# Rank-to-index selection of a product-key router, rewritten in bf16 with ScalarE spreading the indices

## The chip, the cores and the metric

The kernel runs on one core of a Trainium2 chip. Its time is the device time of one execution in microseconds. The core has five engines with an instruction stream of their own (TensorE, VectorE, ScalarE, GpSimd and SyncE, which starts most transfers); they meet only through semaphores.

## What is computed

One step of a decoder layer over 592 tokens (16 meta tokens, 512 of a prompt, 8 sequences of 8): two token mixers side by side, a projection, then a mixture of 16384 experts with product keys. The change lies in the routing of that last part:

```python
v1, i1 = lax.top_k(s1, PEER_TOPK)          # 16 of 128 keys, for each of 8 heads
v2, i2 = lax.top_k(s2, PEER_TOPK)
cand = (v1[..., :, None] + v2[..., None, :]).reshape(n_tok, PEER_HEADS, 256)
sc, ci = lax.top_k(cand, PEER_TOPK)        # 16 of the 256 pairs
e = (jnp.take_along_axis(i1, ci // PEER_TOPK, axis=-1) * PEER_NKEYS
     + jnp.take_along_axis(i2, ci % PEER_TOPK, axis=-1))
gate = jax.nn.softmax(sc, axis=-1)
```

`ci // 16` and `ci % 16` are ranks (0 to 15) in the two sorted lists; the two `take_along_axis` turn them into key indices (0 to 127). Each token's output is then the sum over its 128 chosen experts of `gate * gelu(u[e] . t) * v[e]`.

## The kernel before

**The stages.** The mixers come first, up to about 533 us. Then TensorE computes the hidden values of all 16384 experts for all tokens as 128 *first products* (n = 0 to 127, 128 experts each), in f32 split into a high and a low part. Four products make a *quad*; after every second product an *own product* (L950) does the same two blocks for the last 128 tokens. From about 1370 us on the 128 *second products* (L1025) multiply the gated hidden values by `v`.

**A first product's inputs.** SyncE loads block n of `u` into one of four ring slots. ScalarE copies it to the high part (`split_u`, L1217), and VectorE subtracts to get the low part (`split_u`, L1652); for n = 0 to 7 GpSimd does this. TensorE waits for the low part of block n before product n (`wait_u_low`), and for the gelu of block n - 2, which frees its bank. The gelu (L1239) and that of the own product (L1245) are ScalarE's.

**The routing runs beside the first products.** It goes over five tiles of up to 128 tokens (`TILES`). For tile i, VectorE waits for the scores (`score_copied`), sorts per head with `top16`, casts the key indices to f32 (L1681), subtracts the maximum (`sm_arg`), splits the place of each pair into two ranks (`j16`, `f16`), and for each of the two sides compares the ranks with 0 to 15 (`is_equal`, L1692), multiplies by the indices head by head (L1696) and sums over the 16 places (L1698). Then it forms the gates and the addresses, with which GpSimd scatters the gates of tiles 0 to 2 into DRAM, 384 indirect transfers (L1886). ScalarE waits for all of them before it loads gates for the second products (`wait_gates_added`, L1320).

**The order on VectorE is written out by hand.** In tiles 1 to 4 the helper `after(us)` stands behind each piece of routing work. It adds its argument to a count, and while the count is at least `PITCH` = 6.0 it issues the next low split and adds 1.3 - 6.0:

```python
next_split, worked = [POOL_SPLITS], [0.0]          # POOL_SPLITS = 8
def after(us):
    worked[0] += us
    while worked[0] >= PITCH:
        split_u(next_split[0])
        next_split[0] += 1
        worked[0] += 1.3 - PITCH
```

**The order on ScalarE.** `quad(q)` does the four gelus, the two gelus of own products and the high parts three and four blocks ahead. For tile i ScalarE runs `quad(route_quad(i))` and, for i >= 1, one quad more; then it waits for `sm_arg`, does the Exp of the softmax (L1285) and copies the next tile's scores out of PSUM (L1268). `route_quad(i)` is 0, 2, 6, 10 and 14 for the five tiles, so this work of tiles 1 to 4 stands behind the products up to 15, 31, 47 and 63. TensorE has its scores(i + 1) behind quad `route_quad(i)`.

`link(ins)` lets VectorE wait for its own instruction. `bc(ap, axis, n)` repeats an operand n times along a new axis. The functions that the diff touches follow.

Of the kernel before, what the change touches and what calls it, by code (L numbers as in the profile page):

```python
# [19 lines left out]
BF16 = mybir.dt.bfloat16  # L20
U32 = mybir.dt.uint32
ALU = mybir.AluOpType
ACT = mybir.ActivationFunctionType
AX = mybir.AxisListType


P = 128
# [52 lines left out]
def peer_rows(i):  # L80

    return TBK if i == TILES - 1 else min(P, TA - P * i)
# [7 lines left out]
def route_quad(i):  # L90
    return 0 if i == 0 else FIRST_QUADS + ROUTE_QUADS * (i - 1)
# [52 lines left out]
def bc(ap, axis, n):  # L144

    ap = ap.unsqueeze(axis)
    shape = list(ap.shape)
    shape[axis] = n
    return ap.broadcast_to(shape)


def build(nc, d, o):

    base = ExitStack()
    with base:
# [3 lines left out]
        def sb(stack, name, shape, dt=F32):  # L159
            return stack.enter_context(nc.sbuf_tensor(name, shape, dt))  # L160
# [19 lines left out]
        def cc(name, r=P):  # L180
            a, b = CONST_AT[name]
            return cst[0:r, a:b]
# [7 lines left out]
        def row_select(r):  # L190
# [92 lines left out]
        v16 = sb(rt2, "v16", [P, 3, PH, TOPK])  # L283
        i16 = sb(rt2, "i16", [P, 3, PH, TOPK], U32)
        j16 = sb(rt2, "j16", [P, 2, PH, TOPK], U32)
        f16 = sb(rt2, "f16", [P, 4, PH, TOPK])
        cand = sb(rt2, "cand", [P, TOPK * TOPK])
        pick = sb(rt2, "pick", [P, PH, TOPK, TOPK])
        e12 = sb(rt2, "e12", [P, 3, PH, TOPK])
        den = sb(rt2, "den", [P, 2, PH])  # L290
        rt2.close()
# [51 lines left out]
        y_done, y_copied, hloc_done, h_updated, xwm_ready, yz_ready = map(  # L343
            sem, ["y_done", "y_copied", "hloc_done", "h_updated", "xwm_ready", "yz_ready"])

        score_done, score_copied, top_sorted, sm_arg, sm_exp, gates_ready = map(
            sem, ["score_done", "score_copied", "top_sorted", "sm_arg", "sm_exp", "gates_ready"])
        zero_ready, zeroed = sem("zero_ready"), sem("zeroed")
        gates_added = [sem(f"gates_added{i}") for i in range(TS // P)]
        head_scored, head_copied, e_step, one_hot_step, one_hot_ready, gate_done, gate_copied, gate_stored = map(  # L350
# [692 lines left out]
        def _(act):  # L1043
# [85 lines left out]
            n = 0  # L1129
# [117 lines left out]
            def quad(q, first=False, gate=None):  # L1247
                for j in range(4):
                    n = q * 4 + j
                    gelu(n, j, None if first else q)  # L1250
                    if j % 2 == 1:
                        own_gelu(q * 2 + j // 2, j // 2, first)
                        split_u(n + 3, j - 1, q + 1)
                        split_u(n + 4, j, q + 1)
                    if gate is not None and j == 2:
                        gates_out(gate)

            copy_head(PH - 2)
            copy_head(PH - 1)
# [11 lines left out]
            def gates_out(b):  # L1271
                for q in range(TB // 4):
                    act.wait_ge(gate_done, b * (TB // 4) + q + 1)
                    at = b * TB + 4 * q
                    act.activation(stage[:, :, at:at + 4].rearrange("p e t -> p t e"),
                                   bank[4 + q][:, :].rearrange("p (t e) -> p t e", t=4), ACT.Copy).then_inc(gate_copied, 1)

            for i in range(TILES):
                r = peer_rows(i)
                at = route_quad(i) + (1 if i == 0 else 2)  # L1280
                quad(route_quad(i), first=(i == 0))
                if i >= 1:
                    quad(route_quad(i) + 1)
                act.wait_ge(sm_arg, i + 1)
                act.activation(e12[0:r, 2, :, :], e12[0:r, 2, :, :], ACT.Exp).then_inc(sm_exp, 1)  # L1285
                if i + 1 < TILES:
                    copy_scores(i + 1)
                with act.Fori(at, route_quad(i + 1)) as q:
                    quad(q)
# [52 lines left out]
        def _(dve):  # L1342
            linked = [0]

            def link(ins):
                linked[0] += 1
                ins.then_inc(chain, 1)
                dve.wait_ge(chain, linked[0])
# [293 lines left out]
            def top16(out, idx, src, r, n, rep_x):  # L1642
                vals = rep[0:r, rep_x, 0:n]
                link(dve.max(out[:, 0:8], src))
                dve.max_index(idx[:, 0:8], out[:, 0:8], src)
                link(dve.match_replace(vals, out[:, 0:8], src, -3.0e38))
                link(dve.max(out[:, 8:16], vals))
                dve.max_index(idx[:, 8:16], out[:, 8:16], vals)
# [16 lines left out]
            for i in range(TILES):  # L1665
                r = peer_rows(i)
                if i >= 1:
                    dve.wait_ge(score_copied, 4 * i)
                for hh in range(PH):
                    if i == 0:  # L1670
                        dve.wait_ge(head_copied, hh + 1)
                    for half in range(2):
                        top16(v16[0:r, half, hh, :], i16[0:r, half, hh, :], s12[0:r, half * PH + hh, :], r, NK, half)
                        if i >= 1:
                            after(1.5)
                    cnd = cand[0:r, :].rearrange("p (a b) -> p a b", a=TOPK)
                    link(dve.tensor_tensor(cnd, bc(v16[0:r, 0, hh, :], 2, TOPK), bc(v16[0:r, 1, hh, :], 1, TOPK), ALU.add))
                    top16(v16[0:r, 2, hh, :], i16[0:r, 2, hh, :], cand[0:r, :], r, TOPK * TOPK, hh % 2)
                    if i >= 1:
                        after(3.3)  # L1680
                dve.tensor_copy(f16[0:r, 0:2, :, :], i16[0:r, 0:2, :, :]).then_inc(top_sorted, 1)  # L1681
                dve.wait_ge(top_sorted, i + 1)

                dve.tensor_tensor(e12[0:r, 2, :, :], v16[0:r, 2, :, :], bc(v16[0:r, 2, :, 0], 2, TOPK), ALU.subtract
                                  ).then_inc(sm_arg, 1)
                dve.tensor_scalar(j16[0:r, 0, :, :], i16[0:r, 2, :, :], 4, None, ALU.logical_shift_right)
                link(dve.tensor_scalar(j16[0:r, 1, :, :], i16[0:r, 2, :, :], TOPK - 1, None, ALU.bitwise_and))
                link(dve.tensor_copy(f16[0:r, 2:4, :, :], j16[0:r, :, :, :]))
                pk = pick[0:r, :, :, :].rearrange("p h k j -> p (h k) j")
                for x in range(2):  # L1690
                    rank = f16[0:r, 2 + x, :, :].rearrange("p h k -> p (h k)")
                    link(dve.tensor_tensor(pk, bc(rank, 2, TOPK), bc(cc("iota16", r), 1, PH * TOPK), ALU.is_equal))  # L1692
                    if i >= 1:
                        after(3.3)
                    for hh in range(PH):
                        ins = dve.tensor_tensor(pick[0:r, hh, :, :], pick[0:r, hh, :, :], bc(f16[0:r, x, hh, :], 1, TOPK), ALU.mult)  # L1696
                    link(ins)
                    link(dve.tensor_reduce(e12[0:r, x, :, :].rearrange("p h k -> p (h k)"), pk, AX.X, ALU.add))  # L1698
                    if i >= 1:
                        after(7.5)  # L1700
                dve.wait_ge(sm_exp, i + 1)
                link(dve.tensor_reduce(den[0:r, 0, :], e12[0:r, 2, :, :], AX.X, ALU.add))
                link(dve.reciprocal(den[0:r, 1, :], den[0:r, 0, :]))
                e1, e2 = (e12[0:r, x, :, :].rearrange("p h k -> p (h k)") for x in range(2))
                col = cc("column", r)[:, i:i + 1]
                if i == TILES - 1:
                    dve.tensor_tensor(gate_b[:, :, :], e12[:, 2, :, :], bc(den[:, 1, :], 2, TOPK), ALU.mult)
                    dve.scalar_tensor_tensor(row_index[:, :], e1, float(NK), e2, ALU.mult, ALU.add).then_inc(index_ready, 1)
                    link(dve.scalar_tensor_tensor(w_b[:, :], e2, float(NK), e1, ALU.mult, ALU.add))
                    dve.tensor_scalar(hid_index[:, :], w_b[:, :], 1.0, col, ALU.mult, ALU.add).then_inc(index_ready, 1)  # L1710
                elif i == TILES - 2:
                    dve.tensor_copy(e_o[0:r, 0:2, :], e12[0:r, 0:2, :, :].rearrange("p x h k -> p x (h k)"))
                    dve.tensor_tensor(e_o[0:r, 2, :].rearrange("p (h k) -> p h k", h=PH), e12[0:r, 2, :, :],
                                      bc(den[0:r, 1, :], 2, TOPK), ALU.mult).then_inc(e_step, 1)
                else:
                    dve.tensor_tensor(gate_val[0:r, i, :, :], e12[0:r, 2, :, :], bc(den[0:r, 1, :], 2, TOPK), ALU.mult
                                      ).then_inc(gates_ready, 1)
                    link(dve.scalar_tensor_tensor(w_b[0:r, :], e2, float(NK), e1, ALU.mult, ALU.add))
                    dve.tensor_scalar(gate_at[0:r, i, :], w_b[0:r, :], float(TA), col, ALU.mult, ALU.add
                                      ).then_inc(gates_ready, 1)  # L1720
# [272 lines left out]
```

## Time and profile before

| what | value |
|---|---|
| median of 3 runs | 2017.6 us (2016.31 to 2018.34) |
| profiled execution, its own time | 2015.8 us |
| its span | 2014.0 us |
| TensorE (PE) busy | 1979.7 us, 98% |
| VectorE (DVE) busy | 1211.4 us, 60% |
| GpSimd (POOL) busy | 1105.9 us, 55% |
| ScalarE (ACT) busy | 636.2 us, 32% |

Times inside the run are counted from the start of the span. PE is the matrix engine, PEld its weight loads. An idle time in brackets behind a row of a timeline is that of the engine just before the row, with what ended it. A row's `x` number says how many instructions were merged in it.

### The profile page before, as it was taken

Reading aid. Unit: us, or ns where it says so; the run is one execution under the profiler, and the core shown is the slowest. Engines: PE = TensorE matmul, PEld = TensorE weight load, DVE = VectorE, ACT = ScalarE, POOL = GpSimd, SP = SyncE. Lnnn points to the kernel's source line nnn. Section 1 sums busy time; section 2 is a strip of 40 time slices with the busy share of each in tenths; the row PEclk is TensorE's granted clock in tenths of the full one; section 3 lists DMA queues with packets and bytes.
Section 4 is the critical chain, followed back from the end, with each engine's and each line's share of the span. In section 5 each row is a group of like instructions: output and inputs, shape, how many; then the busy total and the mean of one; then the engine's idle time right before and its main releaser. Section 6 shows DMA issues by size and latency. Waiting matters only on the chain.

```text
span 2014.0 us, 28921 instructions
## 1 busy us (share of the span) xinstructions
PE 1979.7 (98%) x11021; PEld 1772.3 (88%) x11021; DVE 1211.4 (60%) x2243; ACT 636.2 (32%) x935; POOL 1105.9 (55%) x694
## 2 busy tenths in 40 slices
PE   8999999999999999999999999999999999999997
PEld 4678778868999999999999999998999999999996
DVE  4425365646897787778343441114677777777775
ACT  3324123323333232332323333223333333333332
POOL 0113220222358786888888888865566666666310
PEclk8999999999999999999999999999999999999999
DMA  3396003032335455555555555778999999999971
GB/s 152 107 339 203 32 32 89 1 111 101 102 122 122 131 113 141 120 131 131 130 130 120 127 123 125 173 191 284 320 330 325 328 326 327 324 329 323 332 257 49
DMA packets 237285, 365.17 MB, mean 181 GB/s; under 512 B 87777, under 2 KB 178418, under 8 KB 236530
## 3 DMA queue, kind: packets, MB, share of 16 engines
q1 hardware_dynamic: 163570, 294.37, 43.9%
q0 software_dynamic: 72448, 67.41, 16.2%
q10 hardware_dynamic: 1152, 1.84, 0.3%
q8 instruction: 74, 1.21, 0.2%
q14 instruction: 41, 0.34, 0.0%
HBM read 290.15 MB, written 73.38 MB: 181 GB/s over the span
## 4 chain that ended last, share of the span: by engine, by line
PE 95%; DVE 2%; ACT 1%; DMA 1%; SPq 0%; issue 0%; ACTq 0%; POOL 0%; DVEq 0%; POOLq 0%
PE bank L1025 31%; PE bank L941 30%; PE bank L579 9%; PE bank L950 9%; PE bank L885 2%; PE bank L599 2%; PE bank L855 2%; PE bank L807 1%; PE bank L701 1%; PE bank L565 1%; PE bank L672 1%; PE bank L717 1%; PE bank L932 1%; PE bank L985 1%; PE bank L841 1%; DMA ring<-in_v 1%
## 5 line engine op out<-in xcount | busy, mean ns | idle before, releaser
L1886 POOL DMA_INDIRECT gates_scratch<-gate_val,gate_at x384 | 642.7, 1674 | 139.3 <-issue 115.5
L1025 PE MATMUL bank<-W,vsp 128*128 128x448 f32 x3072 | 624.6, 366 | 2.8 <-DVE W L1767 2.8
L1025 PEld LDWEIGHTS bank<-W,vsp 128*128 128x128 f32 x3072 | 578.1, 188 | 48.8 <-issue 3.0
L941 PE MATMUL bank<-xh,usp 128*128 128x448 f32 x2048 | 593.9, 366 | 0.0
L941 PEld LDWEIGHTS bank<-xh,usp 128*128 128x128 f32 x2048 | 384.7, 188 | 30.7 <-ACT gl L1239 0.4
L941 PE MATMUL bank<-xl,usp 128*128 128x448 f32 x1024 | 374.0, 365 | 0.0
L1652 DVE TENSOR_TENSOR usp<-ring,usp 128x1024 fp32r<-128x1024 f32 x120 | 144.5, 1221 | 329.2 <-ACT usp L1217 329.0
L1762 DVE TENSOR_TENSOR vsp<-ring,vsp 128x1024 fp32r<-128x1024 f32 x128 | 157.0, 1227 | 178.6 <-ACT vsp L1304 178.6
L1905 POOL DMA_INDIRECT picked<-in_v,row_index x128 | 149.5, 1168 | 185.5 <-DVE acc L1781 163.0
L1912 POOL DMA_INDIRECT hid_b<-own_hidden_scratch,hid_index x128 | 189.6, 1481 | 63.7 <-issue 38.7
L941 PEld LDWEIGHTS bank<-xl,usp 128*128 128x128 f32 x1024 | 192.5, 188 | 14.2
L579 PE MATMUL bank<-xn,ring 128*128 128x296 f32 x640 | 202.5, 439 | 0.0
L1239 ACT ACTIVATE gl<-bank 128x448 f32<-128x448 f32 x128 | 69.8, 545 | 398.2 <-PE bank L941 398.1
L950 PE MATMUL bank<-usp,xh 128*128 128x256 f32 x1024 | 194.6, 283 | 0.0
L1304 ACT ACTIVATE vsp<-ring 128x1024 fp32r<-128x1024 f32 x128 | 135.7, 1060 | 185.8 <-PE bank L1025 171.1
L950 PEld LDWEIGHTS bank<-usp,xh 128*128 128x128 f32 x1024 | 163.0, 190 | 0.8
L1781 DVE SCALAR_TENSOR_TENSOR acc<-picked,w_b,acc 128x1024 f32<-128x1024 f32 x126 | 160.6, 1280 | 0.2
L1308 ACT ACTIVATE W<-sq 128x448 fp32r<-128x448 f32 x128 | 74.2, 580 | 233.9 <-DVE sq L1757 230.4
L950 PE MATMUL bank<-usp,xl 128*128 128x256 f32 x512 | 144.8, 283 | 0.0
L1217 ACT ACTIVATE usp<-ring 128x1024 fp32r<-128x1024 f32 x128 | 128.2, 1051 | 0.3 <-DMA ring<-in_u 0.3
L579 PEld LDWEIGHTS bank<-xn,ring 128*128 128x128 f32 x640 | 107.8, 191 | 23.2 <-issue 7.3
L1833 POOL TENSOR_TENSOR E<-E,qT 128x2048 f32<-128x2048 f32 (+1 forms) x7 | 29.1, 4159 | 158.0 <-ACT qT L1068 91.2
(278 smaller groups left out, 2054.3 us busy)
## 6 DMA issues: line engine op xcount, KB each, us to landing
ring<-in_u SPq DMA_DIRECT2D x128, 512.0 KB, 3.7
ring<-in_v SPq DMA_DIRECT2D x128, 512.0 KB, 5.6
hidden_scratch<-gl SPq DMA_DIRECT2D x128, 224.0 KB, 1.9
xn<-hidden_scratch SPq DMA_DIRECT2D x128, 224.0 KB, 5.8
G<-gates_scratch SPq DMA_DIRECT2D x120, 224.0 KB, 4.8
gates_scratch<-zero SPq DMA_DIRECT2D x32, 768.0 KB, 8.7
ring<-in_wproj SPq DMA_DIRECT2D x36, 512.0 KB, 4.3
own_hidden_scratch<-glo SPq DMA_DIRECT2D x64, 128.0 KB, 1.7
```

The source lines that it names most:

```text
L579: mm = pe.matmul(bank[2 * (n % 2) + x][:, 0:half], ring[:, n % 4, k * P:(k + 1) * P], src[:, k, at + x * half:at + (x + 1) * half], start= ...
L941: mm = pe.matmul(bank[b][:, 0:TA], w, src[:, k, 0:TA], start=(k == 0 and w is hi and src is xh), stop=(k == KT - 1 and w is lo))
L950: mm = pe.matmul(bank[b][:, 0:2 * P].rearrange("t (a e) -> t a e", a=2), src[:, k, TA:TP], u, start=(k == 0 and u is hi and src is xh), st ...
L1025: mm = pe.matmul(bank[(k + 4) % 8][:, 0:TA], w, W[:, n % 4, z, :], start=(n == 0 and w is hi and z == 0), stop=(n == NE - 1 and w is lo))
L1217: act.activation(usp[:, u_slot(j), 0, :], ring[:, j, :], ACT.Copy).then_inc(uhi_ready, 1)
L1304: act.activation(vsp[:, n % 4, 0, :], ring[:, n % 4, :], ACT.Copy).then_inc(vhi_ready, 1)
L1652: dve.tensor_tensor(usp[:, u_slot(n), 1, :], ring[:, n % 4, :], usp[:, u_slot(n), 0, :].bitcast(F32), ALU.subtract).then_inc(ulo_ready, 1)
L1762: dve.tensor_tensor(vsp[:, n % 4, 1, :], ring[:, n % 4, :], vsp[:, n % 4, 0, :].bitcast(F32), ALU.subtract).then_inc(vlo_ready, 1)
L1781: ins = dve.scalar_tensor_tensor(acc[:, x % 2, :], picked[:, x % NROW, :], w_b[:, x:x + 1], acc[:, x % 2, :], ALU.mult, ALU.add)
L1886: pool.indirect_dma_start(gates_flat, bass.IndirectOffsetOnAxis(ap=gate_at[0:r, i, x:x + 1], axis=0), gate_val[0:r, i, hh, x - hh * TOPK:x ...
L1905: pool.indirect_dma_start(picked[:, x % NROW, :], None, rows_of_v, bass.IndirectOffsetOnAxis(ap=row_index[:, x:x + 1], axis=0)).then_inc(r ...
L1912: pool.indirect_dma_start(hid_b[:, x:x + 1], None, own_flat, bass.IndirectOffsetOnAxis(ap=hid_index[:, x:x + 1], axis=0)).then_inc(picked_ ...
```

## The change

The ranks of both sides go to a bf16 tile `ranks` and are compared in one instruction with a constant `place` (place j at every rank), with the ranks innermost. ScalarE repeats the 16 key indices of each side and head along the ranks into a bf16 tile `spread`, one activation a tile: for tile 0 in the midst of its quad, for the others behind the second quad, ahead of the Exp. VectorE waits for it (`sm_act`, which counts spread and Exp in turn), multiplies both sides in one instruction, and sums the 16 places by halves in four additions. The cast of the key indices moves ahead of the last sort. The wait for the Exp stays where it was. The arguments of `after` are distributed anew: 3.3, 7.5, 3.3 and 7.5 become 7.0, 7.0 and 7.6.

```diff
@@ -283,9 +283,12 @@
         v16 = sb(rt2, "v16", [P, 3, PH, TOPK])
         i16 = sb(rt2, "i16", [P, 3, PH, TOPK], U32)
         j16 = sb(rt2, "j16", [P, 2, PH, TOPK], U32)
-        f16 = sb(rt2, "f16", [P, 4, PH, TOPK])
+        f16 = sb(rt2, "f16", [P, 2, PH, TOPK])
+        ranks = sb(rt2, "ranks", [P, 2 * PH, TOPK], BF16)
+        place = sb(rt2, "place", [P, TOPK, TOPK], BF16)
         cand = sb(rt2, "cand", [P, TOPK * TOPK])
-        pick = sb(rt2, "pick", [P, PH, TOPK, TOPK])
+        pick = sb(rt2, "pick", [P, 2 * PH, TOPK, TOPK], BF16)
+        spread = sb(rt2, "spread", [P, 2 * PH, TOPK, TOPK], BF16)
         e12 = sb(rt2, "e12", [P, 3, PH, TOPK])
         den = sb(rt2, "den", [P, 2, PH])
         rt2.close()
@@ -343,8 +346,8 @@
         y_done, y_copied, hloc_done, h_updated, xwm_ready, yz_ready = map(
             sem, ["y_done", "y_copied", "hloc_done", "h_updated", "xwm_ready", "yz_ready"])
 
-        score_done, score_copied, top_sorted, sm_arg, sm_exp, gates_ready = map(
-            sem, ["score_done", "score_copied", "top_sorted", "sm_arg", "sm_exp", "gates_ready"])
+        score_done, score_copied, top_sorted, sm_arg, sm_act, gates_ready = map(
+            sem, ["score_done", "score_copied", "top_sorted", "sm_arg", "sm_act", "gates_ready"])
         zero_ready, zeroed = sem("zero_ready"), sem("zeroed")
         gates_added = [sem(f"gates_added{i}") for i in range(TS // P)]
         head_scored, head_copied, e_step, one_hot_step, one_hot_ready, gate_done, gate_copied, gate_stored = map(
@@ -1254,6 +1257,14 @@
                         split_u(n + 4, j, q + 1)
                     if gate is not None and j == 2:
                         gates_out(gate)
+                    if first and j == 2:
+                        spread_indices(0)
+
+            def spread_indices(i):
+                r = peer_rows(i)
+                act.wait_ge(top_sorted, i + 1)
+                act.activation(spread[0:r, :, :, :], bc(f16[0:r, :, :, :].rearrange("p x h j -> p (x h) j"), 3, TOPK), ACT.Copy
+                               ).then_inc(sm_act, 1)
 
             copy_head(PH - 2)
             copy_head(PH - 1)
@@ -1281,8 +1292,9 @@
                 quad(route_quad(i), first=(i == 0))
                 if i >= 1:
                     quad(route_quad(i) + 1)
+                    spread_indices(i)
                 act.wait_ge(sm_arg, i + 1)
-                act.activation(e12[0:r, 2, :, :], e12[0:r, 2, :, :], ACT.Exp).then_inc(sm_exp, 1)
+                act.activation(e12[0:r, 2, :, :], e12[0:r, 2, :, :], ACT.Exp).then_inc(sm_act, 1)
                 if i + 1 < TILES:
                     copy_scores(i + 1)
                 with act.Fori(at, route_quad(i + 1)) as q:
@@ -1669,36 +1681,40 @@
                 for hh in range(PH):
                     if i == 0:
                         dve.wait_ge(head_copied, hh + 1)
+                        if hh == 0:
+                            dve.tensor_copy(place[:, :, :], bc(cc("iota16"), 2, TOPK))
                     for half in range(2):
                         top16(v16[0:r, half, hh, :], i16[0:r, half, hh, :], s12[0:r, half * PH + hh, :], r, NK, half)
                         if i >= 1:
                             after(1.5)
                     cnd = cand[0:r, :].rearrange("p (a b) -> p a b", a=TOPK)
                     link(dve.tensor_tensor(cnd, bc(v16[0:r, 0, hh, :], 2, TOPK), bc(v16[0:r, 1, hh, :], 1, TOPK), ALU.add))
+                    if hh == PH - 1:
+                        dve.tensor_copy(f16[0:r, :, :, :], i16[0:r, 0:2, :, :]).then_inc(top_sorted, 1)
                     top16(v16[0:r, 2, hh, :], i16[0:r, 2, hh, :], cand[0:r, :], r, TOPK * TOPK, hh % 2)
                     if i >= 1:
                         after(3.3)
-                dve.tensor_copy(f16[0:r, 0:2, :, :], i16[0:r, 0:2, :, :]).then_inc(top_sorted, 1)
-                dve.wait_ge(top_sorted, i + 1)
 
                 dve.tensor_tensor(e12[0:r, 2, :, :], v16[0:r, 2, :, :], bc(v16[0:r, 2, :, 0], 2, TOPK), ALU.subtract
                                   ).then_inc(sm_arg, 1)
+                dve.wait_ge(sm_arg, i + 1)
                 dve.tensor_scalar(j16[0:r, 0, :, :], i16[0:r, 2, :, :], 4, None, ALU.logical_shift_right)
                 link(dve.tensor_scalar(j16[0:r, 1, :, :], i16[0:r, 2, :, :], TOPK - 1, None, ALU.bitwise_and))
-                link(dve.tensor_copy(f16[0:r, 2:4, :, :], j16[0:r, :, :, :]))
-                pk = pick[0:r, :, :, :].rearrange("p h k j -> p (h k) j")
-                for x in range(2):
-                    rank = f16[0:r, 2 + x, :, :].rearrange("p h k -> p (h k)")
-                    link(dve.tensor_tensor(pk, bc(rank, 2, TOPK), bc(cc("iota16", r), 1, PH * TOPK), ALU.is_equal))
-                    if i >= 1:
-                        after(3.3)
-                    for hh in range(PH):
-                        ins = dve.tensor_tensor(pick[0:r, hh, :, :], pick[0:r, hh, :, :], bc(f16[0:r, x, hh, :], 1, TOPK), ALU.mult)
-                    link(ins)
-                    link(dve.tensor_reduce(e12[0:r, x, :, :].rearrange("p h k -> p (h k)"), pk, AX.X, ALU.add))
-                    if i >= 1:
-                        after(7.5)
-                dve.wait_ge(sm_exp, i + 1)
+                link(dve.tensor_copy(ranks[0:r, :, :], j16[0:r, :, :, :].rearrange("p x h k -> p (x h) k")))
+                pk = pick[0:r, :, :, :]
+                link(dve.tensor_tensor(pk, bc(ranks[0:r, :, :], 2, TOPK), bc(place[0:r, :, :], 1, 2 * PH), ALU.is_equal))
+                if i >= 1:
+                    after(7.0)
+                dve.wait_ge(sm_act, 2 * i + 1)
+                link(dve.tensor_tensor(pk, pk, spread[0:r, :, :, :], ALU.mult))
+                if i >= 1:
+                    after(7.0)
+                for n in (TOPK // 2, TOPK // 4, TOPK // 8):
+                    link(dve.tensor_tensor(pk[:, :, 0:n, :], pk[:, :, 0:n, :], pk[:, :, n:2 * n, :], ALU.add))
+                link(dve.tensor_tensor(e12[0:r, 0:2, :, :].rearrange("p x h k -> p (x h) k"), pk[:, :, 0, :], pk[:, :, 1, :], ALU.add))
+                if i >= 1:
+                    after(7.6)
+                dve.wait_ge(sm_act, 2 * i + 2)
                 link(dve.tensor_reduce(den[0:r, 0, :], e12[0:r, 2, :, :], AX.X, ALU.add))
                 link(dve.reciprocal(den[0:r, 1, :], den[0:r, 0, :]))
                 e1, e2 = (e12[0:r, x, :, :].rearrange("p h k -> p (h k)") for x in range(2))
```

## Rows read from the trace of the kernel before

**Rows 1.** Busy us (instructions) of each engine by stretches, granted clock, DMA.

```profile
core 0: us, PE busy (x) PEld busy (x) DVE busy (x) ACT busy (x) POOL busy (x), PEclk, DMA share, GB/s
520.00:1341.00 821.00, 820.41 (x4887) 773.38 (x4886) 477.41 (x1213) 256.39 (x375) 657.03 (x388) 1.00 0.57 130
1341.00:1370.00 29.00, 26.15 (x150) 24.23 (x149) 6.43 (x7) 7.72 (x11) 7.14 (x5) 0.99 0.86 255
1370.00:1990.00 620.00, 620.00 (x3053) 574.40 (x3054) 444.88 (x518) 208.22 (x256) 339.08 (x256) 1.00 0.88 304
```

**Rows 2.** Timelines of GpSimd and ScalarE's queue: start, us, instruction.

```profile
1347.80 1.56 POOL L1886 DMA_INDIRECT gates_scratch<-gate_val,gate_at  x1 [0.31 <-issue]
...
1364.07 4.29 ACTq L1320 DMA_DIRECT2D G<-gates_scratch  x8
```

**Rows 3.** VectorE's instructions by line and shape: busy us, mean ns, idle before.

```profile
L1652 DVE TENSOR_TENSOR usp<-ring,usp 128x1024 fp32r<-128x1024 f32 x120 | 144.5, 1221 | 329.2 <-ACT usp L1217 329.0
...
L1744 DVE TENSOR_TENSOR oneA<-hotA,gparts 128x2048 bf16<-128x2048 bf16 x12 | 27.4, 2285 | 0.0
L1696 DVE TENSOR_TENSOR pick<-pick,f 128x256 f32<-128x256 f32 x64 | 24.2, 451 | 0.1
...
L1692 DVE TENSOR_TENSOR pick<-f,cst 128x2048 f32<-128x2048 f32 x8 | 19.5, 2436 | 0.2
...
L1698 DVE TENSOR_REDUCE e<-pick 128x128 f32<-128x2048 f32 x8 | 18.3, 2286 | 0.3
...
L1428 DVE TENSOR_SCALAR E<-E 128x2048 f32<-128x2048 f32 x6 | 7.4, 1227 | 0.2
```

**Rows 4.** ScalarE's instructions by line and shape.

```profile
L1217 ACT ACTIVATE usp<-ring 128x1024 fp32r<-128x1024 f32 x128 | 128.2, 1051 | 0.3 <-DMA ring<-in_u 0.3
...
L1275 ACT ACTIVATE stage<-bank 128x512 f32<-128x512 f32 x16 | 15.1, 1100 | 0.6
...
L1106 ACT ACTIVATE E<-E 128x2048 f32<-128x2048 f32 x6 | 11.5, 1912 | 31.9 <-DVE E L1428 31.9
```

**Rows 5.** ScalarE's timeline in tiles 0, 1 and 3.

```profile
556.26 0.55 ACT L1239 ACTIVATE gl<-bank 128x448 f32<-128x448 f32 x1 [4.32 <-PE bank L941]
...
649.20 0.55 ACT L1239 ACTIVATE gl<-bank 128x448 f32<-128x448 f32 x1
...
853.16 1.28 ACT L1285 ACT_TABLE_LOAD   x1
```

**Rows 6.** The chain that ended last: start, us; two first products a row.

```profile
654.61 9.74 PE bank L941 x48
...
863.43 9.74 PE bank L941 x48
...
951.71 9.73 PE bank L941 x48
```

**Rows 7.** VectorE's timeline in tile 4, the low splits 64, 65 and 66.

```profile
940.56 1.23 DVE L1652 TENSOR_TENSOR usp<-ring,usp 128x1024 fp32r<-128x1024 f32 x1 [0.76 <-ACT usp L1217]
...
946.83 1.23 DVE L1652 TENSOR_TENSOR usp<-ring,usp 128x1024 fp32r<-128x1024 f32 x1
...
953.17 1.23 DVE L1652 TENSOR_TENSOR usp<-ring,usp 128x1024 fp32r<-128x1024 f32 x1 [2.92 <-ACT usp L1217]
```

**Rows 8.** ScalarE's timeline in tile 4.

```profile
952.02 2.00 ACT L1217 ACTIVATE usp<-ring 128x1024 fp32r<-128x1024 f32 x2
954.04 1.28 ACT L1285 ACT_TABLE_LOAD   x1
...
957.97 0.55 ACT L1239 ACTIVATE gl<-bank 128x448 f32<-128x448 f32 x1
```

**Rows 9.** VectorE's timeline in tile 0, the cast of the indices.

```profile
552.91 0.28 DVE L1681 CAST f<-i 128x256 f32<-128x256 uint32 x1
```

**Rows 10.** Busy us by stretches of 4 us, behind TensorE's idle time at 1367.

```profile
1369.79:1373.79 4.00, 4.00 (x12) 3.61 (x13) 2.94 (x5) 2.81 (x5) 0.00 (x0) 0.58 0.56 207
1373.79:1377.79 4.00, 4.00 (x21) 3.70 (x21) 1.95 (x3) 1.55 (x2) 2.82 (x3) 1.00 0.81 294
```

## The prediction

> **What bounds the kernel now.** I read first the busy time by stretches [rows 1]. From 520 to 1341 us, the expert products with the routing beside them, TensorE is busy 820.41 of 821 us; from 1370 to 1990, the second products, 620 of 620. Between them, 1341 to 1370, it is idle 29 − 26.15 = 2.85 us. So nothing that VectorE, ScalarE or GpSimd saves while TensorE is busy can shorten the run; the idle time in these stretches, 0.6 + 2.85 = 3.4 us, is all there is to gain, and it is under 0.2% of the run (4.0 us, about what a measurement of this kernel can tell from no change). What can move the time is a new wait of TensorE. So the question is which work TensorE needs next stands behind each moved step.
>
> GpSimd is no second bound. Its last scatter of gates ends at 1347.80 + 1.56 = 1349.36 us, and ScalarE, which waits for all scatters before it loads gates, issues that load at 1364.07 [rows 2]: 14.7 us between them.
>
> **VectorE's own work.** Each of the five tiles now does, for either side, an is_equal over 2048 elements (2.44 us), eight multiplications of 256 (0.451 each) and a sum (2.29): 2 × 8.3 = 16.7 us [rows 3]. The change does both sides at once: an is_equal and a multiplication of 4096 elements, and additions of 2048, 1024, 512 and 256. From 256 and 2048 elements (0.451 and 2.285 us) one element costs 1.02 ns over a fixed 0.19 us, so 4096 cost 4.38 us if bf16 is no faster. The additions (3840 elements, four instructions) are then 4.7 us, and all is 13.5. The other bound is the fastest rate of this engine in the rows, 2048 f32 elements of a tensor_scalar in 1.227 us [rows 3], half the price: 4096 in some 2.29 us, all some 7.2. The only bf16 product in the trace, oneA at L1744, took 2.285 us for 2048 elements, no less than f32, but it reads gparts repeated along the innermost axis; the new operands are 16-bit and run along it. I take 2.29 us, as that repeated operand is the difference, and keep 4.38 for the range. Between 3 and 10 us a tile are saved, all beside a full TensorE: worth nothing by itself.
>
> The Trainium skill, "VectorE: DVE Perf Modes", section "What auto-detection actually checks", says that an operation on two tensors makes two results a cycle if every tensor is 16-bit with step ±1. By that L1744 must be slow, and it is (2.285 us), and the new multiplication takes the lower price; no run here shows it yet. With the rule the stall worked out below is 4.8 us, without it 6.9.
>
> Small parts. The copy to `place` (256 elements, once) and the cast moved ahead of the last sort are a few tenths each, the cast being only moved. For tile 0 the cast stood at 552.91 [rows 9]; before the last sort it is earlier. ScalarE was idle 4.32 us before the gelu at 556.26 [rows 5], which covers tile 0's spread. VectorE then finishes tile 0 sooner and GpSimd starts its scatters sooner, off the path.
>
> **ScalarE's new instruction.** `spread` writes 4096 elements. Rows have 2048 in 1.912 us and 1024 in 1.051 [rows 4]: 0.84 ns each over 0.19 us, so 3.62 us. The dear bound is L1275, a scattered write, 512 elements in 1.10 us, which makes some 7.4 for 4096; `spread` is written in order, so I take 3.62.
>
> In tiles 1 to 4 it stands behind two quads and ahead of Exp, copy_scores and the next gelu, so all of these move back by 3.62 us. For tile 1, gelu 16 ended at 649.20 + 0.55 = 649.75 [rows 5] and now ends at 653.4. TensorE needs it for product 18, which starts at 654.61 [rows 6]. The cover is 1.2 us: no stall here, and one as soon as `spread` takes over 4.8 us.
>
> **The new wait of VectorE.** This is the part that costs. Before its multiplication VectorE now waits for `spread` (sm_act), and queued behind it are low-part splits of u that TensorE waits for one by one. Which ones, the `after` counts say: each adds its microseconds, and every split takes 4.7 off (6.0 − 1.3) once 6.0 are reached. VectorE's first split is that of product 8. Before the is_equal of tile t, 72(t−1) + 50.4 have been added (a tile adds 50.4 for its sorts and 21.6 after them).
>
> - Tile 4: 266.4 added, 56 splits (8 to 63) took 263.2, 3.2 left. Before the change +3.3 gives split 64 and +7.5 split 65, with no wait for ScalarE's Exp ahead of them; the trace has them at 940.56 and 946.83 [rows 7]. With the change +7.0 gives 10.2 and so split 64 alone; then comes the wait; the next +7.0 gives 65 and 66.
> - In the same way splits 19 (tile 1), 35 (tile 2) and 50 (tile 3) are the first behind the wait.
>
> ScalarE comes to `spread` just after TensorE starts products 16, 32, 48 and 64. So the first split behind the wait is needed three products later in tiles 1 and 2, two later in tile 3, and in tile 4 at the very next product, 65.
>
> Tile 3: `spread` starts at 853.16 [rows 5], ends at 856.8; 0.1 for the handoff, 2.29 for the multiplication, 1.22 for the split, 0.1 to TensorE make 860.5. Product 50 starts at 863.43 [rows 6]: hidden by 2.9 us (by 0.8 at 4.38). Tiles 1 and 2 have a product more of cover.
>
> Tile 4: ScalarE ends its two u splits at 954.02, where Exp's table load stood (954.04) [rows 8]. `spread` ends at 954.04 + 3.62 = 957.66, the handoff makes 957.76 (split 66 followed ScalarE's half by 0.1: 952.02 + 1.05 to 953.17 [rows 4, 7, 8]), the multiplication 960.05, split 65 961.27, TensorE 961.37. Product 65 started at 951.71 + 9.73/2 = 956.58 [rows 6]. TensorE stands still for **4.8 us**, and 6.9 at the dearer multiplication. Gelu 64 moves from 957.97 [rows 8] to some 960.5, under the same stall. After it TensorE is full again to the end of the stage, so none is given back.
>
> **The clock.** After the 2.85 us of idle time at 1367 to 1370 the granted clock fell: 12 matmuls in the next 4 us at a mean of 0.58 (part at half clock, 1.2 GHz), then 21 in 4 us at 1.00, 2.4 GHz [rows 10]; 9 matmuls of 0.19 us are 1.7 us lost. A stall of 4.8 us in as full a stretch should bring the same fall: I add 1.7, with bounds of 0 (the fall lies inside the stall) and 2.9 (in proportion to the stall).
>
> **Sum.** 4.8 + 1.7 = 6.5 us. The profiled execution took 2015.8 us (span 2014.0 and 1.8 around it), so 2022.3 for such a one; the median of the runs, 2017.6, lies 1.8 above it, and I forecast 2017.6 + 6.5 = **2024.1 us**, slower by 0.32%.
>
> **The rivals.**
> - bf16 brings no rate (the change doesn't do what it says): 6.9 + 1.7 to 2.9 = 8.6 to 9.8 us, so 2026.2 to 2027.4. For it: L1744. Against it: its repeated operand. 0.12.
> - `spread` is slow, near 7.4 us: then tiles 1 to 3 stall too, by 7.4 − 4.8 = 2.6 each, tile 4 by 8.6, and with a fall of the clock at each 16 to 23 us: 2034 to 2041. It decides from 4.8 us on. For it only a scattered write speaks. 0.05.
> - All is hidden: 2017.6, within 1.5 or so. It needs the spread, the multiplication and split 65 done in the 2.54 us from 954.04 to 956.58, or split 65 ahead of the wait; the split alone takes 1.22, and the count puts it behind. It stands only for an order that I have misread. 0.12.
> - Faster: GpSimd's scatters end some microseconds sooner, so the loads of the turn at 1341 to 1370 run freer, its 2.85 us of idle time go and with them the 1.7 us of low clock: 2017.6 − 4.5 = 2013.1. It decides only if those loads wait for GpSimd, and 14.7 us of slack [rows 2] speak against that. And tile 4 must not stall. 0.02.
>
> **How the numbers follow.** The forecast case has 0.69. Slower by over 0.2% hold it, the dear multiplication and the slow spread: 0.69 + 0.12 + 0.05 = 0.86. Within 0.2%: 0.12; faster: 0.02. The range leaves out the hidden case, the faster one and the slow spread (0.19). Its low end is the 4.8 us stall with no loss of clock, 2022.4, less 1.3 for the spread of the runs shown: 2021.1. Its high end is the dear multiplication with 2.9 for the clock, 2027.4, and 1.1 for the runs: 2028.5.
>
> **What the profile after would show.** TensorE idle some 5 us once, near 957 us, released by VectorE's low split (L1652 now); the granted clock low for some microseconds behind it; ScalarE's `spread` of 3.6 us five times; VectorE waiting some 14 us for it in tile 4; the multiplication at 2.3 us (4.4 if the rate is not had); no stall in tiles 0 to 3; the turn at the second products as before, later by 6 us. I would be wrong if split 65 runs ahead of the multiplication of tile 4, or if TensorE goes on at 956.6 with it missing.

## The result, and the profile after

| | before | after |
|---|---|---|
| median of 17 runs of each | 2016.62 us | 2024.37 us |
| of these, the runs below 2025 us: median (how many) | 2016.15 us (13) | 2023.86 us (9) |
| of these, the runs above 2025 us: median (how many) | 2028.17 us (4) | 2034.58 us (8) |
| time after / before, with its 95% interval | 1 | 1.0045 (1.0027 to 1.0063) |
| profile: start of product 0 to start of the second products | 836.11 us | 843.38 us |
| profile: second products | 620.11 us | 633.54 us |
| the profiled execution's own time | 2015.8 us | 2035.32 us |

The change makes the kernel slower by 0.45%, 5.4 to 12.7 us by the interval; the medians differ by 7.7 us below the gap at 2025 us and by 6.4 above it. The forecast was 2024.1 us, with a range of 2021.1 to 2028.5.

At one granted clock the second products run at some 202 ns a matmul in six of the ten profiles here (620.1 to 621.3 us in all; before is one) and at some 206 in the other four (630.8 to 633.5 us; after is one), which no experiment explains, so the profiles are compared by the stretch ahead, from product 0 to the start of the second products. There after is longer by 843.38 − 836.11 = **7.3 us**.

The busy time by stretches of after, as [rows 1] has it for before:

```profile
core 0: us, PE busy (x) PEld busy (x) DVE busy (x) ACT busy (x) POOL busy (x), PEclk, DMA share, GB/s
520.00:1341.00 821.00, 815.82 (x4838) 768.21 (x4837) 443.04 (x1138) 273.04 (x379) 654.36 (x388) 1.00 0.56 128
```

TensorE was busy 820.41 of these 821 us, and is now busy for 815.82: 4.6 us are gone in one place, as the waits of TensorE in the same work (520 to 1000 us) say (columns: total us, times, longest):

```profile
PE bank L944 <- DVE usp L1664: 4.6, 1, 4.6
PE bank L912 <- ACT s L1225: 0.6, 1, 0.6
```

A first product (L944) waits once for VectorE's low split of u (L1664). The chain that ended last shows where (start, us, what):

```profile
947.82 2.89 PE bank L953 x24
...
951.01 2.00 ACT usp L1220 x2
953.01 3.51 ACT spread L1266
...
956.54 2.30 DVE pick L1709
...
958.87 1.24 DVE usp L1664
...
960.15 7.62 PE bank L944 x24
967.77 2.88 PE bank L953 x24
```

It is tile 4. In [rows 6] this place has TensorE's matmuls alone. Now the chain leaves TensorE for ScalarE's two u splits and `spread`, VectorE's multiplication and split 65, and comes back at 960.15 with product 65. VectorE's timeline there, to be read beside [rows 7] (in brackets its idle time and what ended it):

```profile
936.38 2.29 DVE L1705 TENSOR_TENSOR pick<-ranks,place 128x4096 bf16<-128x4096 bf16 x1
939.55 1.23 DVE L1664 TENSOR_TENSOR usp<-ring,usp 128x1024 fp32r<-128x1024 f32 x1 [0.88 <-ACT usp L1220]
956.54 2.29 DVE L1709 TENSOR_TENSOR pick<-pick,spread 128x4096 bf16<-128x4096 bf16 x1 [15.76 <-ACT spread L1266]
958.87 2.36 DVE L1664 TENSOR_TENSOR usp<-ring,usp 128x1024 fp32r<-128x1024 f32 x2
961.15 2.40 DVE L1713 TENSOR_TENSOR pick<-pick 128x2048 bf16<-128x2048 bf16 x3
```

VectorE is idle for 15.76 us and does split 65 only behind the multiplication. In before it did it at 946.83 [rows 7]. The wait of TensorE is 4.57 us, and the clock adds to it:

```profile
955.58:960.15 4.57, 0.00 (x1) 0.00 (x1) 3.57 (x3) 4.36 (x5) 4.26 (x2) 0.85 0.18 0
960.15:964.15 4.00, 4.00 (x11) 3.58 (x12) 3.86 (x6) 0.00 (x0) 3.39 (x3) 0.50 0.75 176
964.15:967.77 3.62, 3.62 (x17) 3.30 (x16) 2.50 (x7) 0.00 (x0) 3.01 (x3) 0.80 0.31 14
967.77:971.77 4.00, 4.00 (x31) 3.91 (x31) 0.00 (x0) 1.55 (x3) 3.39 (x3) 1.00 0.36 58
```

These are the busy times by stretches around the stall. For the first 4 us behind it the granted clock is 0.50 (1.2 GHz), then 0.80 as a mean, then 1.00 (2.4 GHz). Product 65 takes 7.62 us (in the chain) instead of 9.73/2 = 4.87: 2.75 us lost. 4.57 + 2.75 = 7.3 us is the whole difference of the stretch.

VectorE's and ScalarE's new instructions by shape (busy us, mean ns, idle before):

```profile
L1705 DVE TENSOR_TENSOR pick<-ranks,place 128x4096 bf16<-128x4096 bf16 x4 | 9.2, 2293 | 0.1
L1709 DVE TENSOR_TENSOR pick<-pick,spread 128x4096 bf16<-128x4096 bf16 x4 | 9.2, 2292 | 22.2 <-ACT spread L1266 22.1
...
L1266 ACT ACTIVATE spread<-f 128x4096 bf16<-128x4096 f32 x4 | 14.4, 3610 | 1.1 <-DVE f L1693 1.1
```

### The profile page after: what moved, and what is told of

It is laid out like the page before. It is cut to its first block, busy times and chain, and to the rows that moved or that the text cites. A ratio compares the mean times of both kernels' runs of the same rounds, so it can differ in the third digit from the quotient of the medians.

```text
span 2033.5 us, 28856 instructions
## 1 busy us (share of the span) xinstructions
PE 1994.4 (98%) x11021; PEld 1773.9 (87%) x11021; DVE 1180.4 (58%) x2174; ACT 653.4 (32%) x940; POOL 1111.2 (55%) x694
## 4 chain that ended last, share of the span: by engine, by line
PE 94%; DVE 2%; ACT 1%; DMA 1%; SPq 0%; issue 0%; ACTq 0%; POOL 0%; DVEq 0%; POOLq 0%
PE bank L1028 31%; PE bank L944 30%; PE bank L582 9%; PE bank L953 9%; PE bank L888 2%; PE bank L602 2%; PE bank L858 2%; PE bank L810 1%; PE bank L704 1%; PE bank L568 1%; PE bank L675 1%; PE bank L720 1%; PE bank L935 1%; PE bank L988 1%; DMA ring<-in_v 1%; PE bank L844 1%
## 5 line engine op out<-in xcount | busy, mean ns | idle before, releaser
L1028 PE MATMUL bank<-W,vsp 128*128 128x448 f32 x3072 | 638.1, 369 | 2.8 <-DVE W L1783 2.8
L944 PE MATMUL bank<-xh,usp 128*128 128x448 f32 x2048 | 595.9, 367 | 4.6 <-DVE usp L1664 4.6
L944 PEld LDWEIGHTS bank<-xh,usp 128*128 128x128 f32 x2048 | 386.2, 189 | 35.8 <-DVE usp L1664 5.0
L944 PE MATMUL bank<-xl,usp 128*128 128x448 f32 x1024 | 375.1, 366 | 0.0
L1664 DVE TENSOR_TENSOR usp<-ring,usp 128x1024 fp32r<-128x1024 f32 x120 | 144.6, 1222 | 336.5 <-ACT usp L1220 336.2
L1928 POOL DMA_INDIRECT hid_b<-own_hidden_scratch,hid_index x128 | 194.9, 1523 | 69.8 <-issue 38.7
L944 PEld LDWEIGHTS bank<-xl,usp 128*128 128x128 f32 x1024 | 193.2, 189 | 14.3
L1242 ACT ACTIVATE gl<-bank 128x448 f32<-128x448 f32 x128 | 69.3, 544 | 384.6 <-PE bank L944 384.5
```

The costliest lines, as they stand in the source:

```text
L944: mm = pe.matmul(bank[b][:, 0:TA], w, src[:, k, 0:TA], start=(k == 0 and w is hi and src is xh), stop=(k == KT - 1 and w is lo))
L1028: mm = pe.matmul(bank[(k + 4) % 8][:, 0:TA], w, W[:, n % 4, z, :], start=(n == 0 and w is hi and z == 0), stop=(n == NE - 1 and w is lo))
L1664: dve.tensor_tensor(usp[:, u_slot(n), 1, :], ring[:, n % 4, :], usp[:, u_slot(n), 0, :].bitcast(F32), ALU.subtract).then_inc(ulo_ready, 1)
L1928: pool.indirect_dma_start(hid_b[:, x:x + 1], None, own_flat, bass.IndirectOffsetOnAxis(ap=hid_index[:, x:x + 1], axis=0)).then_inc(picked_ ...
```

## The experiments

The theory under test (the wait): what costs is VectorE's wait for `spread`, since the low split that TensorE needs next is queued behind it; neither VectorE's arithmetic nor ScalarE's 3.6 us cost anything by themselves. Its rivals: ScalarE's longer stream delays the gelu that TensorE needs; or the bf16 work in itself, with its traffic, slows something. The stretch is that of the table above; without a stall it came out between 835.35 and 836.72 us in five profiles, so differences below 1.5 us say nothing.

| kernel | stretch, us | TensorE's waits in it | time / before (95%) |
|---|---|---|---|
| before | 836.11 | none | 1 |
| after | 843.38 | split, 4.6 | 1.0045 (1.0027 to 1.0063) |
| e1: splits ahead of the wait | 836.72 | gelu, 0.2 | 0.9994 (0.9967 to 1.0021) |
| e2: spread one gelu earlier | 835.48 | none | 0.9988 (0.9961 to 1.0015) |
| e3: before, with a spread that nobody reads | 836.47 | gelu, 0.2 | 1.0009 (0.9981 to 1.0037) |
| e4: VectorE alone | 835.35 | none | 0.9996 (0.9970 to 1.0023) |
| e5: 2.3 us more behind the wait | 844.79 | split, 6.9 | 1.0030 (0.9999 to 1.0060) |
| e6: spread twice in tiles 1 to 3 | 852.52 | gelu, 3 times, 7.0 in all; split, 4.6 | one run, 2031.09 us |
| e7: before, with the wait alone | 850.95 | split, 5.6, 5.5 and 0.3 | 1.0061 (1.0036 to 1.0087) |
| e8: a quarter of the spread in tile 4 | 839.51 | split, 2.0 | one run, 2031.58 us |

"None" leaves out the 0.6 us behind the copied scores, ahead of product 0, and the 2.3 to 3.7 us at the turn to the second products, which every kernel has. The gelu's 0.2 us in e1 and e3 lie at 1358 and 1361 us, by the last first products, some 400 us behind the tiles.

**e1, the splits ahead of the wait.** Both steps of 7.0 of the `after` count stand ahead of VectorE's wait.

```diff
                 if i >= 1:
-                    after(7.0)
+                    after(14.0)
                 dve.wait_ge(sm_act, 2 * i + 1)
                 link(dve.tensor_tensor(pk, pk, spread[0:r, :, :, :], ALU.mult))
-                if i >= 1:
-                    after(7.0)
```

> Both counts of 7.0 are added ahead of VectorE's wait for the spread, so split 65 (and 19, 20, 35, 50, 51, 66) is issued before it; all else is the changed kernel. Theory (split 65 stood behind the wait): TensorE has no idle time near 956 us, product 65 takes 4.87 us again, the granted clock stays at 1.00 there, and the time is that of the kernel before, 2016.6 us within 2. Rival A (ScalarE's spread itself, which moves Exp, score copies, gelus and loads back): the 7 to 8 us stay, some 2024. Rival B (the 16-bit instructions of VectorE slow TensorE or the loads as a whole): some 2024 too, without an idle time.

The chain in tile 4 is TensorE's alone again, as before:

```profile
950.43 9.73 PE bank L944 x48
```

and VectorE's timeline has split 65 beside split 64, far ahead of the wait, which stays (3.23 us):

```profile
939.28 2.36 DVE L1664 TENSOR_TENSOR usp<-ring,usp 128x1024 fp32r<-128x1024 f32 x2 [0.88 <-ACT usp L1220]
951.83 1.22 DVE L1664 TENSOR_TENSOR usp<-ring,usp 128x1024 fp32r<-128x1024 f32 x1 [10.18 <-ACT usp L1220]
956.28 2.29 DVE L1709 TENSOR_TENSOR pick<-pick,spread 128x4096 bf16<-128x4096 bf16 x1 [3.23 <-ACT spread L1266]
```

The multiplication starts at 956.28 as late as in after (all of this execution lies 0.27 us earlier), with TensorE already in product 65, which began at 950.43 + 9.73/2 = 955.3. So neither the late spread nor the late multiplication costs anything; the split behind them does.

**e2, the spread one gelu earlier.** In tiles 1 to 4 `spread` stands behind the third gelu of the second quad, and not behind the quad.

```diff
-            def quad(q, first=False, gate=None):
+            def quad(q, first=False, gate=None, tile=None):
...
-                    if first and j == 2:
-                        spread_indices(0)
+                    if tile is not None and j == 2:
+                        spread_indices(tile)
...
-                    quad(route_quad(i) + 1)
-                    spread_indices(i)
+                    quad(route_quad(i) + 1, tile=i)
```

> ScalarE does the spread of tiles 1 to 4 in the midst of the second quad (behind its third gelu), as tile 0 does in its own quad; VectorE is unchanged. Theory: the spread of tile 4 ends at 943.5 + 3.6 = 947.2, split 65 is done by some 950.8, before TensorE wants it at 955.6; no idle time, 2016.6 us within 2. In tile 1 the cast is done about 1 us after that gelu, so ScalarE waits a little, under cover. Rival A: as much ScalarE work as before, so the 7 us stay or move. Rival B: they stay.

VectorE's order is that of after; ScalarE's new instruction lies in the gap between two gelus. ScalarE's and VectorE's timelines, and the chain from product 64 on:

```profile
944.80 3.61 ACT L1266 ACTIVATE spread<-f 128x4096 bf16<-128x4096 f32 x1
948.45 2.29 DVE L1708 TENSOR_TENSOR pick<-pick,spread 128x4096 bf16<-128x4096 bf16 x1 [6.30 <-ACT spread L1266]
950.77 1.22 DVE L1663 TENSOR_TENSOR usp<-ring,usp 128x1024 fp32r<-128x1024 f32 x1
952.07 9.73 PE bank L944 x48
```

Split 65 is still behind the multiplication, but done at 951.99; product 65 is due at 952.07 + 9.73/2 = 956.9, and TensorE doesn't stand still. What decides is when the wait ends against the split's due time, not that there is a wait.

**e3, before with a spread that nobody reads.** The kernel before gets ScalarE's spread at the same place in tiles 1 to 4; VectorE doesn't wait for it.

```diff
+            def spread_indices(i):
+                r = peer_rows(i)
+                act.wait_ge(top_sorted, i + 1)
+                act.activation(spread[0:r, :, :, :], bc(f16[0:r, 0:2, :, :].rearrange("p x h j -> p (x h) j"), 3, TOPK), ACT.Copy)
...
                     quad(route_quad(i) + 1)
+                    spread_indices(i)
```

> The kernel before with the spread added on ScalarE in tiles 1 to 4 at the place that the change gave it; nobody reads it and VectorE doesn't wait for it. Theory: hidden. The gelu of product 16 ends some 3.6 us later, at 653.3, still 1.2 ahead of product 18; 2016.6 us within 2. Rival A: 2020 to 2024. Rival B: 2016.6.

TensorE waits nowhere in the tiles: ScalarE's 3.6 us are covered. In tile 1 the gelus of products 16 and 17 (merged in one row) and product 18 stand so:

```profile
654.18 0.98 ACT L1240 ACTIVATE gl<-bank 128x448 f32<-128x448 f32 x2
656.10 9.74 PE bank L942 x48
```

Gelu 16 ends near 654.18 + 0.55 = 654.7, 1.4 us ahead of product 18 (1.2 was forecast). The rival of ScalarE's longer stream is out.

**e4, VectorE alone.** ScalarE does nothing; VectorE multiplies by the bf16 indices, repeated 16 times along the innermost axis.

```diff
-        f16 = sb(rt2, "f16", [P, 2, PH, TOPK])
+        f16 = sb(rt2, "f16", [P, 2, PH, TOPK], BF16)
...
-                dve.wait_ge(sm_act, 2 * i + 1)
-                link(dve.tensor_tensor(pk, pk, spread[0:r, :, :, :], ALU.mult))
+                link(dve.tensor_tensor(pk, pk, bc(f16[0:r, :, :, :].rearrange("p x h j -> p (x h) j"), 3, TOPK), ALU.mult))
...
-                dve.wait_ge(sm_act, 2 * i + 2)
+                dve.wait_ge(sm_act, i + 1)
```

> The changed kernel without ScalarE's spread: VectorE multiplies by the 16-bit indices repeated along the ranks. Theory: no wait for ScalarE is left, so no idle time of TensorE near 956; 2016.6 us within 2. The multiplication reads an operand repeated along the innermost axis and takes 4.4 us in place of 2.29. Rival A: 2016.6. Rival B: some 2024.

VectorE's multiplication by shape:

```profile
L1699 DVE TENSOR_TENSOR pick<-pick,f 128x4096 bf16<-128x4096 bf16 x4 | 17.7, 4420 | 0.0
```

The multiplication takes 4.42 us, nearly double that of after, and the kernel is no slower than before: 2.1 us of VectorE in each tile were bought with a wait that costs 7.3 us once. The bf16 arithmetic is no cause of the loss; e1 and e2, which have all of it, say the same.

**e5, 2.3 us more behind the wait.** In tile 4 the compare is done a second time, ahead of the multiplication.

```diff
                 dve.wait_ge(sm_act, 2 * i + 1)
+                if i == TILES - 1:
+                    link(dve.tensor_tensor(pk, bc(ranks[0:r, :, :], 2, TOPK), bc(place[0:r, :, :], 1, 2 * PH), ALU.is_equal))
```

> The changed kernel with the comparison of tile 4 done once more between the wait and the multiplication, 2.33 us more ahead of split 65. Theory: TensorE's idle time before product 65 grows from 4.57 to 6.9 us, and the time by 2.3 and what the clock makes of a longer stall (0 to 1.5): 2026.5 to 2028.5. Rival A (ScalarE's added time): no growth, 2024.4.

TensorE's wait, and product 65 in the chain:

```profile
PE bank L944 <- DVE usp L1664: 6.9, 1, 6.9
961.91 6.68 PE bank L944 x24
```

The stall grew from 4.57 to 6.9 us, by the 2.3 added: every microsecond between the wait and split 65 goes straight to TensorE. The forecast of the time was missed: 2026.5 to 2028.5, and the median of ten runs is 2023.09 us, with an interval that holds 1 (0.9999 to 1.0060). The clock's part had been taken to stay or grow, and it shrank: product 65 took 6.68 us, a loss of 1.8 against 2.75 in after. So the stretch grew by only 1.4 us, about as much as such stretches differ without a stall. What e5 shows, it shows by the length of the stall and not by the time.

**e6, the spread twice in tiles 1 to 3.** The instruction is issued a second time, with the same result.

```diff
                 act.wait_ge(top_sorted, i + 1)
+                if 1 <= i < TILES - 1:
+                    link(act.activation(spread[0:r, :, :, :], bc(f16[0:r, :, :, :].rearrange("p x h j -> p (x h) j"), 3, TOPK), ACT.Copy))
```

> The changed kernel with the spread done twice in tiles 1 to 3, 3.6 us more on ScalarE. Theory: gelus 16, 32 and 48 end at 652.2 + 3.6 = 655.8 (and so on), past the start of products 18, 34 and 50 at 653.6: three new stalls of some 2.2 us, two of them released by ScalarE's gelu and in tile 3 by that or by split 50 (both near 864.7); the stall of tile 4 stays at 4.6. With or without a fall of the clock behind each, 7 to 14 us above the changed kernel. If the cover were wide, there would be none.

The waits of TensorE from 600 to 1000 us, in the chain the first products behind the stalls of tiles 1, 3 and 4, and the busy time by stretches behind those of tiles 1 and 3 (the number ahead of the DMA share is the granted clock):

```profile
PE bank L944 <- ACT gl L1242: 7.0, 3, 2.3
PE bank L944 <- DVE usp L1666: 4.6, 1, 4.6
```
```profile
655.80 9.99 PE bank L944 x48
...
869.77 11.70 PE bank L944 x48
...
969.46 6.68 PE bank L944 x24
```
```profile
655.80:659.80 4.00, 4.00 (x20) 3.71 (x21) 2.36 (x2) 1.61 (x3) 3.39 (x3) 1.00 0.77 155
869.77:873.77 4.00, 4.00 (x12) 3.58 (x13) 3.79 (x8) 1.61 (x3) 3.39 (x3) 0.57 0.79 139
```

Three stalls behind the gelu (L1242) of 7.0/3 = 2.3 us: the second spread's 3.6 less 2.3 is a cover of 1.3 us, and the forecast had 1.2. The cover is as thin as it was read, and the stretch is 852.52 − 843.38 = 9.1 us longer than that of after, within the 7 to 14 forecast. Behind stalls of nearly one length the products lost 9.99 − 9.73 = 0.26 us in tile 1, where the granted clock stayed at 1.00, and 11.70 − 9.73 = 1.97 in tile 3, where it was 0.57. And behind the same stall of 4.6 us as in after, product 65 lost 6.68 − 4.87 = 1.8 us here and 2.75 there.

**e7, before with the wait alone.** All of the kernel before in f32, but VectorE waits for ScalarE's Exp, which it needs later anyway, already ahead of the first side's multiplications.

```diff
                     if i >= 1:
                         after(3.3)
+                    if x == 0:
+                        dve.wait_ge(sm_exp, i + 1)
                     for hh in range(PH):
```

> The kernel before, f32 and without a spread, with the one wait for ScalarE's Exp moved from behind the selection to the front of the first multiplication. Theory: the wait alone makes stalls where a split that is wanted at once stands behind it. Behind it stand splits 49 in tile 3 and 65 in tile 4, each behind 2.77 + 2.29 us of work: 49 is ready near 861.1 and wanted at 855.7, 65 near 962.1 and wanted at 956.6; two stalls of some 5.4 us, with some 2.7 of low clock behind each: 2016.6 + 16 = 2032. In tiles 1 and 2 no stall. Rival A: no change, 2016.6.

TensorE's waits, and the chain in tile 3 and at the end of the stall in tile 4:

```profile
PE bank L941 <- DVE usp L1652: 11.3, 3, 5.6
```
```profile
853.28 1.28 ACT L1285
...
854.98 2.78 DVE pick L1698 x8
...
857.78 2.29 DVE e L1700
...
860.09 1.24 DVE usp L1652
...
861.37 6.57 PE bank L941 x24
...
969.47 7.08 PE bank L941 x24
```

One earlier wait, with no new work on any engine, makes the kernel 0.61% slower (0.36 to 0.87): the same chain as in after, from ScalarE through VectorE's selection and a split to TensorE, in tile 3 and again in tile 4, 11.1 us of stall and 1.70 + 2.21 of loss in the products behind. The third wait, 0.27 us at 592.66, comes from the same early wait in tile 0; the forecast didn't have it. Its 16 us in all (0.8%) lie in the interval; it had taken 2.7 us of low clock at each of the two stalls. It is the wait's place that costs.

**e8, a quarter of the spread in tile 4.** It leaves out 12 of the 16 blocks there, so that tile 4's indices are not those of the reference.

```diff
-                act.activation(spread[0:r, :, :, :], bc(f16[0:r, :, :, :].rearrange("p x h j -> p (x h) j"), 3, TOPK), ACT.Copy
+                g = 4 if i == TILES - 1 else 2 * PH
+                act.activation(spread[0:r, 0:g, :, :], bc(f16[0:r, :, :, :].rearrange("p x h j -> p (x h) j")[:, 0:g, :], 3, TOPK), ACT.Copy
```

> The changed kernel with only 4 of the 16 blocks of the spread written in tile 4, so that the indices of that tile are wrong (the rest is the changed kernel). The spread takes 1.05 us in place of 3.61. Theory: TensorE's idle time before product 65 is 4.57 - 2.56 = 2.0 us. It shows whether a stall of 2 us still brings the low clock behind it: product 65 at 7.6 us if so, at 4.9 if not. Rival A: stall and time shrink as well, since ScalarE does less; this run tells only the sizes.

The chain in tile 4:

```profile
954.23 0.95 ACT spread L1267
...
955.21 2.30 DVE pick L1710
...
957.53 1.24 DVE usp L1665
...
958.82 6.72 PE bank L944 x24
```

With a spread of 0.95 us, 2.6 less than 3.51, the stall is 2.0 us, 2.6 less than 4.57: it follows the spread one for one, and even a spread that takes no time would leave 1 us of it. Product 65 lost 6.72 − 4.87 = 1.85 us, as much as behind e5's 6.9; of the two values in the forecast, 7.6 with the low clock and 4.9 without, it has neither.

## Why the prediction was right

**Nothing to gain.** Right. VectorE's saving brought nothing: e1, e2 and e4, all with the bf16 selection and no stall, lie within 0.2% of before, and their intervals hold 1. No version beats before, since TensorE is full in this stretch.

**VectorE's work.** The compare and the multiplication took 2.29 us each, the lower price. The repeated operand is the difference, as the forecast chose: e4's multiplication has it and takes 4.42 (the dear bound was 4.38). The Trainium skill, "VectorE: DVE Perf Modes", section "What auto-detection actually checks", gives the double rate if every tensor is 16-bit with step ±1, and the Trainium skill, "Vector Engine (DVE) Microarchitecture Reference", section 5.1, the single rate where one of two 2-byte inputs is one element read 16 times. The 2.29 and 4.42 us agree with both.

**ScalarE's instruction.** 3.61 us, against 3.62 forecast. Tile 1's cover of 1.2 us is confirmed by e3 (1.4) and by e6 (1.3).

**The wait.** Right in place, cause and size: split 65 is the first behind it in tile 4, the only one of the four that is late; 4.57 us of stall, 4.8 forecast. e1 (the split moved), e2 (the wait ended earlier), e4 (no wait), e5 and e8 (the work between them longer and shorter) and e7 (the wait with nothing else of the change) move the stall as this says.

**The clock.** The mechanism was right and the size off: 2.75 us lost, 1.7 taken, within the bounds of 0 and 2.9. The step was to take the loss from the turn at 1370 [rows 10]. It is no fixed price: behind stalls of 2.0 to 6.9 us the products lost 0.26 to 2.75, and not in the order of the stalls; and the 0.26 are not the clock's (1.00 there, e6). The bound in proportion to the stall has no ground either (e5: 6.9 us of stall, 1.8 of loss).

**The sum.** 7.3 us by the profiles against 6.5 forecast, of which the clock is +1.05 and the stall −0.2. That the total comes so near is in part luck: the 2024.1 started from a median of 2017.6 for before, 1.0 us above that of the 17 runs, and added 6.5 where the medians differ by 7.75; and the median of after, 2024.37, is the highest of its nine times below 2025 us.

The rivals fell: the rate is had, the spread isn't slow, and it isn't hidden. The rival of the earlier scatters lacked its premise. GpSimd's first scatter did start sooner, at 569.17 and not 574.55, but the last one did not; in after it is

```profile
1348.24 1.56 POOL L1902 DMA_INDIRECT gates_scratch<-gate_val,gate_at  x1 [0.30 <-issue]
```

against 1347.80 in before [rows 2]. TensorE's idle time at the turn is the same, 2.84 us and 2.85. So what earlier scatters would be worth there stays untested.

**Left open.** What sets the clock's loss behind a stall: why it differs between stalls of one length (e6), and between after and e6 behind the same 4.6 us.

## What to carry to other kernels

When an engine's stream feeds the one that bounds the kernel, a new wait in it costs what stands behind it: find the first instruction behind the wait that the bounding engine needs, its due time, and when the wait ends. If it is late, move that instruction ahead of the wait or the awaited work earlier (e1 and e2 each took away the whole loss). Work saved on an engine that isn't the bound isn't worth a wait: e4 spends 2.1 us more a tile on VectorE than after and is no slower than before.

## What the runs showed of the hardware

**The clock falls behind short stalls, and not always.** Behind 2.0 us of standing still (e8) the granted clock of the next 4 us was 0.68, and product 65 lost 1.85 us; behind 2.3 us in tile 3 of e6 it was 0.57, with 1.97 lost; behind 2.3 us in tile 1 of e6 it stayed at 1.00, with 0.26 lost.

**VectorE slows down beside GpSimd's subtractions.** In tile 0, where GpSimd does splits of u, two timelines of after show it, VectorE's and GpSimd's:

```profile
549.65 2.37 DVE L1693 CAST f<-i 128x256 f32<-128x256 uint32 x1
559.87 6.54 DVE L1713 TENSOR_TENSOR pick<-pick 128x2048 bf16<-128x2048 bf16 x3
```
```profile
546.93 4.94 POOL L1890 TENSOR_TENSOR usp<-ring,usp 128x1024 fp32r<-128x1024 f32 x2 [7.99 <-ACT usp L1220]
559.53 5.89 POOL L1890 TENSOR_TENSOR usp<-ring,usp 128x1024 fp32r<-128x1024 f32 x2 [7.66 <-ACT usp L1220]
```

The moved cast took 2.37 us, to 0.15 us behind the end of GpSimd's pair at 551.87; in the kernel before it stood behind that work and took 0.28 [rows 9]. The three additions took 6.54 us, 2.40 in tile 4. The Trainium skill, "SBUF — State Buffer", section "Who interferes with whom", says that VectorE in a two-port mode, which a cast can enter, contends with GpSimd for a shared pair of ports, and that whoever issues second is blocked. It also says that a VectorE instruction with two inputs in SBUF contends with a GpSimd instruction that reads SBUF. The cast that ends with GpSimd's pair and the slow additions agree; which mode the cast ran in, no run shows. It cost nothing here: TensorE waits for nothing in tile 0 of after.
